# Adding the residual of four token tiles by identity products on TensorE, in the tail of a mixer and MoE layer

## The chip, the cores and the metric

The kernel runs on one core of a Trainium2 chip. The metric is the device time of one execution in microseconds (us); the median of several executions counts.

## The reference, cut to what matters

The layer has a mixing sub-layer and a mixture of experts over 640 tokens of 1024 channels. The tail, with which this case deals, is the last residual add and the final norm:

```python
def rmsnorm(x, g):
    xf = x.astype(jnp.float32)
    r = xf * lax.rsqrt(jnp.mean(xf * xf, axis=-1, keepdims=True) + EPS)
    return (r * g.astype(jnp.float32)).astype(x.dtype)
...
    xn = rmsnorm(x, norm_ffn_g) * (1 + sc2) + sh2
    x = x + g2 * hier_moe(xn, w_rg, b_rg, w_re, b_re, w1, w3, w2)
    return x, s_f, s_b
...
    y_prompt = rmsnorm(xp, final_norm_g)
    y_sample = rmsnorm(xs, final_norm_g)
```

Each token goes to two of 32 experts, so its final row is the residual row plus two result rows, and then the norm.

## The kernel before

The tokens lie in five tiles of 128. The experts run one after the other; the result rows of all but the last are scattered to memory (`expert_out_rows`), while those of the last stay on the chip in `last_y`. When the rows are all out, SyncE reads for each tile `t` the two row sets back into `got[t]`, 1 MB a tile; the residual rows come back into `x` a little earlier by another pair of transfers (`x1_back`). TensorE sums a tile in two PSUM banks, one for each half of its columns: `last_rows` picks the rows of the last expert by a selection matrix of 64 partitions, and `sum_rows` adds rows by a product with the identity. VectorE adds the two row sets of `got[t]` (`row_sum`), for tiles 0 to 2 also the residual, and TensorE then adds that sum. ScalarE squares the sum from PSUM for the norm, VectorE scales it (`final_norm`), and SyncE stores the tile. Tile 4 uses the banks of tile 0, so it starts on TensorE when tile 0 is scaled (`out_ready`).

Of the kernel before, what the change touches and what calls it, by code (L numbers as in the profile page):

```python
# [19 lines left out]
EXPERTS = 32  # L20
# [22 lines left out]
MOD_TURNS = ((4, 5), (6,), (7,), (8,), (9,))  # L43
LATE_MODS = (10, 11)
LATE_AT = (96, 64)
PE_RESIDUAL = 3
ROW_MODS = (4, 5, 6, 7, 8, 9)
ROW_TURNS = {1: 0, 3: 1}

# [29 lines left out]
ALU = mybir.AluOpType  # L79
# [59 lines left out]
def layer(nc, a, y_prompt, y_sample, new_f, new_b):  # L139
# [8 lines left out]
    with ExitStack() as ctx:  # L148
        def sb(name, shape, dt=F32):
            return ctx.enter_context(nc.sbuf_tensor(name, shape, dt))  # L150

        def sem(name):
            return ctx.enter_context(nc.semaphore(name))
# [24 lines left out]
        x = sb("x", [P, NT, D])  # L178
# [99 lines left out]
        def tagged(t, j):  # L278
# [90 lines left out]
        xe_mm, xe_ready, gu_mm, silu_done, hid_done, ht_mm, ht_ready, down_mm, y_ev = (sem(n) for n in (  # L369
            "xe_mm", "xe_ready", "gu_mm", "silu_done", "hid_done", "ht_mm", "ht_ready", "down_mm", "y_ev"))  # L370
# [3 lines left out]
        y_all, ov_step, x1_out, x1_back = sem("y_all"), sem("ov_step"), [sem(f"x1_out{n}") for n in range(3)], sem("x1_back")  # L374
        got_in = [sem(f"got_in{t}") for t in range(NT)]
        x2_mm, x2_dve = sem("x2_mm"), sem("x2_dve")
# [130 lines left out]
        def sum_bank(t, half):  # L507

            return bank[(2 * t + half) % 8]
# [669 lines left out]
        def _(pe):  # L1179
# [522 lines left out]
            def sum_rows(t, rows_, first, last_, halves=(0, 1)):  # L1702

                for half in halves:
                    for n, r in enumerate(rows_):
                        ins = pe.matmul(sum_bank(t, half)[:, :], ident, r[:, SL * half:SL * half + SL],  # L1706
                                        start=(first and n == 0), stop=(last_ and n == len(rows_) - 1))
                    if last_:
                        ins.then_inc(x2_mm, 1)

            def last_rows(t, first, last_):

                for half in range(2):
                    part_ = slice(BLK * half, BLK * half + BLK)
                    pe.matmul(sum_bank(t, half)[:, :], from_last[part_, t, :], last_y[part_, :], start=first, stop=last_)

            pe.wait_ge(x1_back, 16 * 2)
            pe.wait_ge(last_ready, 1)
            pe.wait_ge(y_ev, EXPERTS)
            for t in range(4):  # L1720
                if t == PE_RESIDUAL:
                    sum_rows(t, (x[:, t, :],), True, False)
                last_rows(t, t != PE_RESIDUAL, False)
            for t in range(3):
                pe.wait_ge(x2_dve, t + 1)
                sum_rows(t, (got[t][:, 0, :],), False, True)
            t = NT - 1
# [13 lines left out]
        def _(dve):  # L1741
            steps = [0]

            def then(ins):

                steps[0] += 1
                ins.then_inc(step, 1)
                dve.wait_ge(step, steps[0])

            def tt(out, in0, in1, op):  # L1750
                return dve.tensor_tensor(out, in0, in1, op)  # L1751
# [115 lines left out]
            for n in range(2 * (NT - 1)):  # L1867
                dst = (q, kk)[n // (NT - 1)]
                t = n % (NT - 1) + 1
# [452 lines left out]
            def row_sum(t):  # L2322

                dve.wait_ge(got_in[t], 16)
                a_, b_ = got[t][:, 0, :], got[t][:, 1, :]
                if t == PE_RESIDUAL:
                    tt(a_, a_, b_, ALU.add).then_inc(x2_dve, 1)
                    return
                if t == 0:
                    dve.wait_ge(x1_back, 16 * 2)  # L2330
                then(tt(a_, a_, b_, ALU.add))
                tt(a_, a_, x[:, t, :], ALU.add).then_inc(x2_dve, 1)

            def last_half(t):

# [6 lines left out]
            def final_norm(t):  # L2342
# [5 lines left out]
                for half in range(2):  # L2348
# [3 lines left out]
                                             in1=g_fin[:, cols], op0=ALU.mult, op1=ALU.mult).then_inc(out_ready, 1)  # L2352

            row_sum(0)
            row_sum(1)
            final_norm(0)
            row_sum(2)
            final_norm(1)
            row_sum(3)
# [31 lines left out]
```

## Time and profile before

| what | value |
|---|---|
| time, median of 3 runs | 655.53 us (654.91 to 659.09) |
| the profiled execution's own time | 655.16 us |
| its span in the trace | 652.7 us |
| TensorE busy | 595.6 us, 91% of the span |
| VectorE busy | 323.7 us, 50% |
| ScalarE busy | 154.0 us, 24% |
| DMA queue q1 | 166.33 MB, 65.5% of 16 engines' span |

The span is what the trace covers of one execution. The busy shares are averages over the whole layer; the change acts in the last 30 us of it, so the tail is read from its own rows: start and length of the pieces, and what each waited for.

### The profile page before, as it was taken

What the parts mean: (1) busy time and instruction counts of PE and PEld (TensorE: products, weight loads), DVE (VectorE), ACT (ScalarE), POOL (GpSimd) and SP (SyncE); (2) the same over time, 40 slices, a digit from 0 to 9 for tenths busy, and PEclk for the clock granted to TensorE, in tenths of its full rate; (3) what the DMA queues carried; (4) which work ended last, traced back from release to release, by engine and by line L of the source; (5) the groups of instructions that cost most, each with busy time, mean ns of one, the idle gap of its engine ahead of it and who ended that gap; (6) DMA issues with size and microseconds to landing.
All of it is one profiled execution on the core that took longest, in us unless ns stands there. A gap on an engine that the chain in (4) does not pass through costs nothing.

```text
span 652.7 us, 9020 instructions
## 1 busy us (share of the span) xinstructions
PE 595.6 (91%) x3679; PEld 424.8 (65%) x3679; DVE 323.7 (50%) x650; ACT 154.0 (24%) x298; POOL 154.7 (24%) x125
## 2 busy tenths in 40 slices
PE   3799999999999999999999798999999878887875
PEld 3569999988888876744788696555555434444421
DVE  1443117816070326736977864455456655254347
ACT  5234532113223213346221111101101000100123
POOL 0041642333432300013620111222212211111200
PEclk9989999999999999999999889999999998899999
DMA  7985640753303059987961989999999999999984
GB/s 268 386 320 194 219 162 1 264 193 124 113 17 130 0 176 372 382 296 273 340 215 75 390 316 381 416 419 417 420 418 415 421 419 414 422 419 416 402 346 175
DMA packets 53452, 188.42 MB, mean 289 GB/s; under 512 B 6000, under 2 KB 6184, under 8 KB 42272
## 3 DMA queue, kind: packets, MB, share of 16 engines
q1 hardware_dynamic: 45176, 166.33, 65.5%
q0 software_dynamic: 7264, 18.86, 7.7%
q10 hardware_dynamic: 968, 2.63, 1.1%
q8 instruction: 30, 0.49, 0.3%
q14 instruction: 14, 0.11, 0.0%
HBM read 172.28 MB, written 21.79 MB: 297 GB/s over the span
## 4 chain that ended last, share of the span: by engine, by line
PE 72%; DMA 16%; DVE 6%; SPq 2%; ACT 2%; issue 1%; DVEq 0%; POOLq 0%; ACTq 0%
DMA ring<-in_w_up_e 12%; PE bank L1227 12%; PE bank L1228 11%; PE bank L1229 11%; PE bank L1581 10%; PE bank L1601 5%; PE bank L1443 3%; PE bank L1186 3%; SPq L564 2%; PE bank L1203 2%; PE bank L1526 2%; PE bank L1573 2%; DMA arena_cd<-expert_in_rows,idx 1%; PE bank L1463 1%; PE bank L1281 1%; PE bank L1706 1%
## 5 line engine op out<-in xcount | busy, mean ns | idle before, releaser
L1581 PE MATMUL bank<-ring,arena_ab 128*64 128x256 f32 x336 | 78.1, 386 | 12.4 <-DMA ring<-in_w_up_e 12.0
L753 POOL TENSOR_TENSOR w_lo<-ring,w_hi 128x1024 fp32r<-128x1024 f32 x25 | 61.3, 2453 | 109.8 <-ACT w_hi L940 109.8
L1585 PE MATMUL bank<-ring,arena_ab 128*64 128x256 f32 x336 | 78.1, 386 | 0.0
L1581 PEld LDWEIGHTS bank<-ring,arena_ab 128*64 128x64 f32 x336 | 45.9, 139 | 45.7 <-DMA ring<-in_w_up_e 18.0
L1751 DVE TENSOR_TENSOR arena_ab<-arena_ab,bank 64x256 f32<-64x256 f32 x32 | 19.4, 607 | 104.8 <-ACT arena_ab L1123 104.7
L1227 PE MATMUL bank<-arena_ab_r,w_hi 128*128 128x320 f32 x192 | 61.6, 321 | 3.7 <-DVE xn_lo L1751 3.6
L1227 PE MATMUL bank<-w_hi,arena_ab_r 128*128 128x512 f32 x160 | 63.3, 396 | 0.0
L1228 PE MATMUL bank<-w_lo,arena_ab_r 128*128 128x512 f32 x160 | 62.9, 393 | 0.0
L1229 PE MATMUL bank<-w_hi,xn_lo 128*128 128x512 f32 x160 | 62.8, 392 | 0.0
L861 POOL DMA_INDIRECT expert_out_rows<-arena_ab,row_out x31 | 31.5, 1016 | 129.7 <-DVE arena_ab L1751 123.9
L1228 PE MATMUL bank<-xn_lo,w_hi 128*128 128x320 f32 x192 | 59.4, 310 | 0.0
L1229 PE MATMUL bank<-arena_ab_r,w_lo 128*128 128x320 f32 x192 | 59.2, 308 | 0.0
L1123 ACT ACTIVATE arena_ab<-bank 64x256 f32<-64x256 f32 x32 | 12.0, 375 | 192.6 <-PE bank L1585 192.6
L940 ACT ACTIVATE w_hi<-ring 128x1024 fp32r<-128x1024 f32 x25 | 26.5, 1061 | 114.1 <-PE bank L1229 114.1
L1585 PEld LDWEIGHTS bank<-ring,arena_ab 128*64 128x64 f32 x336 | 45.9, 139 | 0.0
L1601 PE MATMUL bank<-ring,arena_ab 128*64 128x512 f32 x168 | 40.7, 605 | 0.7 <-ACT arena_ab L1127 0.7
L1227 PEld LDWEIGHTS bank<-arena_ab_r,w_hi 128*128 128x128 f32 x192 | 36.4, 190 | 6.8 <-issue 5.0
L1229 PEld LDWEIGHTS bank<-arena_ab_r,w_lo 128*128 128x128 f32 x192 | 36.6, 191 | 0.0
L1228 PEld LDWEIGHTS bank<-xn_lo,w_hi 128*128 128x128 f32 x192 | 36.5, 190 | 0.0
L1229 PEld LDWEIGHTS bank<-w_hi,xn_lo 128*128 128x128 f32 x160 | 30.0, 188 | 7.2
L1228 PEld LDWEIGHTS bank<-w_lo,arena_ab_r 128*128 128x128 f32 x160 | 30.1, 188 | 6.7
L1227 PEld LDWEIGHTS bank<-w_hi,arena_ab_r 128*128 128x128 f32 x160 | 30.1, 188 | 6.6
(319 smaller groups left out, 1111.6 us busy)
## 6 DMA issues: line engine op xcount, KB each, us to landing
ring<-in_w_ada SPq DMA_DIRECT2D x11, 2048.0 KB, 12.6
ring<-in_w_down_e SPq DMA_DIRECT2D x21, 1024.0 KB, 23.9
ring<-in_w_gate_e SPq DMA_DIRECT2D x21, 1024.0 KB, 21.0
ring<-in_w_up_e SPq DMA_DIRECT2D x21, 1024.0 KB, 23.9
ring<-in_w_in SPq DMA_DIRECT2D x6, 2048.0 KB, 8.4
arena_ab<-in_w_down_e SPq DMA_DIRECT2D x15, 512.0 KB, 24.8
expert_out_rows<-ring SPq DMA_DIRECT2D x1, 5120.0 KB, 21.8
x<-in_w_gate_e SPq DMA_DIRECT2D x5, 1024.0 KB, 25.9
```

Source lines behind the costliest of these rows:

```text
L753: pool.tensor_tensor(as_piece(w_lo[p_ % 2], p_), piece_of(w, p_), as_piece(w_hi[p_ % 2], p_), ALU.subtract).then_inc(w_lo_ready, 1)
L861: pool.indirect_dma_start(half_rows, bass.IndirectOffsetOnAxis(ap=column, axis=0), ysb[:, p_, :], None, bounds_check=2 * 2 * TOK - 1, oob_ ...
L940: act.activation(as_piece(w_hi[piece % 2], piece), piece_of(w, piece), ACT.Copy).then_inc(w_hi_ready, 1)
L1186: last = pe.matmul(out[32 * j:32 * j + 32, :], cs[:, kt, :], w[:, kt, :], start=(kt < 4), stop=(kt >= 4))
L1227: pe.matmul(out, lhs[0], rhs[0], start=start, stop=False)
L1228: pe.matmul(out, lhs[0], rhs[1], start=False, stop=False)
L1229: return pe.matmul(out, lhs[1], rhs[0], start=False, stop=stop)
L1443: last = pe.matmul(bank[n % 4][:, :], lhs, w[:, kt, :], start=(kt == 0), stop=(kt == KT - 1))
L1581: pe.matmul(bank[2 + p_][0:BLK, 0:DE], lhs, w_gate(s)[:, kt, :], start=(kt == 0), stop=(kt == KT - 1))
L1585: last = pe.matmul(bank[2 + p_][BLK:2 * BLK, 0:DE], lhs, up_rows(s, kt), start=(kt == 0), stop=(kt == KT - 1))
L1601: last = pe.matmul(bank[6 + p_][BLK * half:BLK * half + BLK, :], hidT[:, p_, c, :], down_half(s, c, half), start=(c == 0), stop=(c == 1))
L1751: return dve.tensor_tensor(out, in0, in1, op)
```

## The change

For tiles 0 to 3 alike, the residual is added by `sum_rows` on TensorE as the first product into the banks, ahead of all `last_rows`. VectorE only adds the two result rows. The wait for the last expert's rows (`y_ev`) stands in two steps, since the banks of tile 3 are those in which the last two experts' results lay.

```diff
-PE_RESIDUAL = 3
...
             pe.wait_ge(x1_back, 16 * 2)
             pe.wait_ge(last_ready, 1)
-            pe.wait_ge(y_ev, EXPERTS)
+            pe.wait_ge(y_ev, EXPERTS - 1)
             for t in range(4):
-                if t == PE_RESIDUAL:
-                    sum_rows(t, (x[:, t, :],), True, False)
-                last_rows(t, t != PE_RESIDUAL, False)
+                if t == 3:
+                    pe.wait_ge(y_ev, EXPERTS)
+                sum_rows(t, (x[:, t, :],), True, False)
+            for t in range(4):
+                last_rows(t, False, False)
             for t in range(3):
                 pe.wait_ge(x2_dve, t + 1)
                 sum_rows(t, (got[t][:, 0, :],), False, True)
...
                 dve.wait_ge(got_in[t], 16)
                 a_, b_ = got[t][:, 0, :], got[t][:, 1, :]
-                if t == PE_RESIDUAL:
-                    tt(a_, a_, b_, ALU.add).then_inc(x2_dve, 1)
-                    return
-                if t == 0:
-                    dve.wait_ge(x1_back, 16 * 2)
-                then(tt(a_, a_, b_, ALU.add))
-                tt(a_, a_, x[:, t, :], ALU.add).then_inc(x2_dve, 1)
+                tt(a_, a_, b_, ALU.add).then_inc(x2_dve, 1)
```

## Rows read from the trace of the kernel before

**Rows 1.** Timeline of the tail, TensorE: start us, us, instruction, [idle before <- releaser].

```profile
624.84 2.85 PE L1715 MATMUL bank<-arena_ab,arena_cd 64*128 64x512 f32 x12 [1.79 <-DMA x<-residual_rows]
...
627.62 1.98 PE L1706 MATMUL bank<-x,kept 128*128 128x512 f32 x4
...
629.53 1.13 PE L1715 MATMUL bank<-arena_ab,arena_cd 64*128 64x512 f32 x4
...
631.43 1.99 PE L1706 MATMUL bank<-ring,kept 128*128 128x512 f32 x4 [0.77 <-DVE ring L1751]
```

**Rows 2.** Chain that ended last, in the tail: start us, us, what.

```profile
634.86 1.41 DVE ring L2351 x2
636.26 1.14 DVE ring L1751
637.41 0.02 issue
637.43 1.24 DVE ring L1751
...
638.71 3.70 PE bank L1706 x8
```

## The prediction

> In the tail two queues hold each other. TensorE fills the banks from 624.84, when the residual has landed, until 630.66, and at 631.43 it starts tile 0's sum, 0.77 us after running dry, when VectorE's second add is done [rows 1]. Tile 0 is scaled by 636.27; only then does VectorE add tile 2's rows, in two adds, and TensorE takes tile 2 at 638.71 and stays busy into tile 4 [rows 2].
>
> The change removes one add per tile from VectorE and puts 12 more records on TensorE. Eight such records in a row took 3.70 us, so 12 cost about 5.2 us after allowing for the end of the pipeline [rows 2]. They can't start before the residual lands at 624.84, since TensorE waited for that transfer and not for the last expert [rows 1]; the split wait therefore brings nothing. One switch between the two kinds of product falls away, some 0.3 us. TensorE is thus free for tile 0's sum at about 635.5 in place of 631.43, 4.1 us later, although VectorE's single add would be done near 630.1. Tile 0 took 4.84 us from that sum to the end of its scaling [rows 1, 2], so it ends near 640.35. Tile 2 then needs one add instead of two, 1.2 us in place of 2.45 [rows 2], and TensorE takes it at about 641.6 in place of 638.71. Behind it the order of work is unchanged, so the end moves by 4.1 - 1.2 = 2.9 us.
>
> The strongest way to the other side: the residual lands some 5 us earlier than in this trace, so that the 12 records hide in the wait for the result rows; then two adds of 1.2 us leave the chain and the time is about 653.1 us.
>
> I predict 658.4 us, with a range of 656.3 to 660.4. Chances: faster by over 1% 0.02, within 1% 0.92, slower by over 1% 0.06.

## The result and the profile after

The kernel takes 658.79 us after the change (median of 22 runs, 656.97 to 662.40) and 656.73 us before it (22 runs). The ratio is 1.0044 with a 95% interval of 1.0028 to 1.0061: slower by 2.9 us (1.8 to 4.0), which is 0.0044 of 656.73 us. The two medians are 2.06 us apart, which lies in that interval.

The timeline of the changed kernel's tail shows where TensorE is (start us, us, instruction, [idle before <- releaser]). L1600 is the last expert's product, L1705 `sum_rows`, L1714 `last_rows`, L1752 an add on VectorE. Each row stands for x records, and a record is one matrix instruction: a product on 512 columns shows as two of them.

```profile
624.31 1.94 PE L1600 MATMUL bank<-ring,arena_ab 128*64 128x512 f32 x8 [0.37 <-ACT arena_ab L1126]
...
628.12 7.13 PE L1705 MATMUL bank<-x,kept 128*128 128x512 f32 x16 [1.87 <-DMA x<-residual_rows]
...
631.63 1.23 DVE L1752 TENSOR_TENSOR ring<-ring 128x1024 f32<-128x1024 f32 x1 [4.65 <-DMA ring<-expert_out_rows]
...
635.18 3.70 PE L1714 MATMUL bank<-arena_ab,arena_cd 64*128 64x512 f32 x16
...
638.81 3.70 PE L1705 MATMUL bank<-ring,kept 128*128 128x512 f32 x8
```

The row at 628.12 answers to the first two of [rows 1]: TensorE still waits for the residual's transfer, and all sixteen residual records now stand ahead of the rest. (The row at 635.18 is `last_rows`, and the row at 638.81 is the sums of tiles 0 and 1.) VectorE has the sum of tile 0's result rows at 632.86 (631.63 + 1.23), but the product that uses it starts at 638.81, 5.95 us later. Before, that product waited for VectorE (0.77 us, [rows 1]); now it waits for TensorE's own queue, and the row has no bracket at all, since the engine never stood idle ahead of it.

The chain that ended last, from there on (start us, us, what):

```profile
638.88 1.93 PE bank L1705 x4
...
642.24 1.41 DVE ring L2346 x2
643.65 1.14 DVE ring L1752
644.79 0.04 issue
644.83 5.40 PE bank L1705 x8
```

This answers to [rows 2]. VectorE scales tile 0 (L2346), and behind that it needs one add of 1.14 us, where two adds stood before. The eight records that start with tile 2's sum are the same work as before, but took 5.40 us instead of 3.70. The windows of the same trace give the reason (first the stretch, then busy time of each engine; PEclk is the granted clock as a share of full speed):

```profile
core 0: us, PE busy (x) PEld busy (x) DVE busy (x) ACT busy (x) POOL busy (x), PEclk, DMA share, GB/s
642.30:644.80 2.50, 0.21 (x1) 0.00 (x0) 2.50 (x4) 0.94 (x4) 0.00 (x0) 1.00 0.12 48
644.80:648.00 3.20, 3.17 (x5) 1.36 (x6) 2.81 (x5) 0.89 (x3) 0.00 (x0) 0.58 0.43 174
```

TensorE hardly worked for 2.5 us, and then got 0.58 of its clock, as a mean over records at the full and at half the clock. So this trace holds two candidates for the loss: the queue ahead of tile 0's sum, and the half clock behind the wait for tile 2. It also holds a third difference that is neither: the last expert's product starts at 624.31 in it and at 621.11 in the trace before, though nothing ahead of that point was changed. These are two rows of the timeline before; the second is tile 2's sum, with its wait:

```profile
621.11 1.94 PE L1601 MATMUL bank<-ring,arena_ab 128*64 128x512 f32 x8 [0.37 <-ACT arena_ab L1127]
...
638.71 1.98 PE L1706 MATMUL bank<-ring,kept 128*128 128x512 f32 x4 [2.90 <-DVE ring L1751]
```

In further traces of the kernel before it starts at 620.64 and 621.14, in the variants below between 621.05 and 622.60. Spans of single traces are therefore not compared; the tail is counted from that product.

### The profile page after: what moved, and what is told of

It is laid out like the page before. It is cut to its first block, busy times and chain, and to the rows that moved or that the text cites. A ratio compares the mean times of both kernels' runs of the same rounds, so it can differ in the third digit from the quotient of the medians.

```text
span 660.5 us, 9040 instructions
## 1 busy us (share of the span) xinstructions
PE 604.3 (91%) x3691; PEld 430.3 (65%) x3691; DVE 320.3 (48%) x647; ACT 154.0 (23%) x298; POOL 154.6 (23%) x125
## 4 chain that ended last, share of the span: by engine, by line
PE 72%; DMA 16%; DVE 5%; SPq 3%; ACT 2%; issue 1%; DVEq 0%; POOLq 0%; ACTq 0%
DMA ring<-in_w_up_e 12%; PE bank L1226 12%; PE bank L1227 11%; PE bank L1228 11%; PE bank L1580 9%; PE bank L1600 5%; PE bank L1442 3%; PE bank L1185 3%; PE bank L1705 2%; DMA x<-residual_rows 2%; SPq L563 2%; PE bank L1202 2%; PE bank L1525 2%; PE bank L1572 2%; PE bank L1462 1%; DMA arena_cd<-expert_in_rows,idx 1%
## 5 line engine op out<-in xcount | busy, mean ns | idle before, releaser
L1580 PE MATMUL bank<-ring,arena_ab 128*64 128x256 f32 x336 | 76.4, 380 | 14.2 <-DMA ring<-in_w_up_e 13.8
L1584 PE MATMUL bank<-ring,arena_ab 128*64 128x256 f32 x336 | 76.5, 381 | 0.0
L1580 PEld LDWEIGHTS bank<-ring,arena_ab 128*64 128x64 f32 x336 | 45.1, 137 | 46.9 <-DMA ring<-in_w_up_e 20.2
L1752 DVE TENSOR_TENSOR arena_ab<-arena_ab,bank 64x256 f32<-64x256 f32 x32 | 19.5, 608 | 105.2 <-ACT arena_ab L1122 105.2
L1584 PEld LDWEIGHTS bank<-ring,arena_ab 128*64 128x64 f32 x336 | 45.1, 137 | 0.0
L1600 PE MATMUL bank<-ring,arena_ab 128*64 128x512 f32 x168 | 40.7, 605 | 0.7 <-ACT arena_ab L1126 0.7
```

Of the source, the lines that this page charges most:

```text
L1580: pe.matmul(bank[2 + p_][0:BLK, 0:DE], lhs, w_gate(s)[:, kt, :], start=(kt == 0), stop=(kt == KT - 1))
L1584: last = pe.matmul(bank[2 + p_][BLK:2 * BLK, 0:DE], lhs, up_rows(s, kt), start=(kt == 0), stop=(kt == KT - 1))
L1600: last = pe.matmul(bank[6 + p_][BLK * half:BLK * half + BLK, :], hidT[:, p_, c, :], down_half(s, c, half), start=(c == 0), stop=(c == 1))
```

## The experiments

Two theories were tried. The queue theory: 12 more records on TensorE delay tile 0's sum, and with it everything behind. The clock theory: what costs is TensorE's half clock after its wait for tile 2. Each edit but the last is made to the changed kernel, and the ratios are to the kernel before in 35 runs beside them (median 656.70 us).

**VectorE's saving alone.** TensorE without the residual products of tiles 0 to 2:

```diff
                 if t == 3:
                     pe.wait_ge(y_ev, EXPERTS)
-                sum_rows(t, (x[:, t, :],), True, False)
+                    sum_rows(t, (x[:, t, :],), True, False)
             for t in range(4):
-                last_rows(t, False, False)
+                last_rows(t, t != 3, False)
```

> VectorE as in the changed kernel (one add a tile), TensorE without the residual products of tiles 0 to 2; their residual is left out of the sum, so this is the saving on VectorE alone. Queue theory (the time is lost because 12 more records stand on TensorE ahead of tile 0's sum): tile 0's sum starts some 5.8 us after the residual landed (6.6 before, 10.7 changed), tile 2's at 11.9 (13.9 before, 16.7 changed), end 2.0 us before that of the kernel before, ratio to it 0.997. Clock theory (the time is lost because TensorE waits longer for tile 2's rows and then runs at half clock for 3 us, as in the trace of the changed kernel): TensorE waits here about as long ahead of tile 2 (2.5 us), so the half clock shows again, costs 1.7 us, and the ratio is about 1.000.

Measured: 654.72 us (12 runs), ratio to the kernel before 0.9970 (0.9948 to 0.9992). The chain of this run:

```profile
624.79 1.98 PE bank L1705 x4
626.77 3.63 PE bank L1714 x16
630.41 1.93 PE bank L1705 x4
...
635.17 1.14 DVE ring L1752
636.31 0.04 issue
636.35 5.40 PE bank L1705 x8
```

Tile 0's sum starts 5.6 us after TensorE's first product, tile 2's 11.6 us after it. (One change between the two kinds of product is saved in it too, an estimated 0.2 us: in the changed kernel 16 records 0.43 us apart make 6.88 us, and the other kind started 7.06 us after the first of them.) The half clock is in this trace too (5.40 us), and yet the kernel is faster than the one before. The clock theory forecast 1.000; the interval leaves that out.

**TensorE's cost alone.** TensorE as changed, VectorE with its two adds back:

```diff
-                tt(a_, a_, b_, ALU.add).then_inc(x2_dve, 1)
+                if t == 3:
+                    tt(a_, a_, b_, ALU.add).then_inc(x2_dve, 1)
+                    return
+                if t == 0:
+                    dve.wait_ge(x1_back, 16 * 2)
+                then(tt(a_, a_, b_, ALU.add))
+                tt(a_, a_, x[:, t, :], ALU.add).then_inc(x2_dve, 1)
```

> TensorE as in the changed kernel (residual products of all four tiles), VectorE as before (two adds for tiles 0 to 2); the residual of tiles 0 to 2 is counted twice, so this is the cost on TensorE alone. Queue theory: tile 0's sum 10.7 us after the residual landed, as in the changed kernel; tile 2's at 18.0, as the two adds come back behind tile 0's scaling; end 4.1 us behind the kernel before, ratio 1.006, or 1.009 where the clock also halves. Clock theory: nothing of it comes from the queue, so without a half clock in the tail the ratio is 1.000, with it 1.003.

Measured: 660.11 us (12 runs), ratio 1.0058 (1.0033 to 1.0083). Its chain:

```profile
626.19 7.13 PE bank L1705 x16
633.33 3.63 PE bank L1714 x16
636.96 1.93 PE bank L1705 x4
...
641.73 1.14 DVE ring L1752
...
644.17 5.40 PE bank L1705 x8
```

Tile 0's sum starts 10.8 us after the first product, tile 2's 18.0 us after it, as the queue theory had it. The clock theory's 1.003 for a trace with the half clock is just below the interval, the queue theory's 1.006 in its middle. The two halves alone, -0.30% and +0.58%, add up to less than the +0.44% of both together. The intervals are too wide to show this, but the tails in the table below have the same gap (-2.1 and +4.1 against +2.9 us), and it has a likely reason: with VectorE's saving alone tile 0's sum starts 1.0 us earlier than before (5.6 us after the first product, 6.6 before), while in the changed kernel the queue sets that sum, and only the add saved ahead of tile 2 counts.

**The residual's landing.** Tile 4's residual gets its own semaphore, so that the products of tiles 0 to 3 don't wait for it:

```diff
-            sp.dma_start(x[:, 4, :], kept_rows[:, 4, :]).then_inc(x1_back, 16)
+            sp.dma_start(x[:, 4, :], kept_rows[:, 4, :]).then_inc(kept_in, 16)
...
-            pe.wait_ge(x1_back, 16 * 2)
+            pe.wait_ge(x1_back, 16)
...
             pe.wait_ge(out_ready, 2)
+            pe.wait_ge(kept_in, 32)
```

> The changed kernel, but TensorE's products on tiles 0 to 3 no longer wait for the residual of tile 4, which lands last: it has its own semaphore, waited for ahead of tile 4's product. All work is kept. Queue theory: TensorE starts the products when the last expert's product is done, some 1.2 to 1.8 us earlier, and every later step of the tail moves by that: tile 0's sum at about 9.2 us after tile 4's residual landed in place of 10.7; ratio to the kernel before about 1.002 in place of 1.0044. Clock theory: TensorE's wait ahead of tile 2 is as long as in the changed kernel, so the half clock stays and the end too, apart from the shift.

Measured: 659.07 us (12 runs), ratio 1.0037 (1.0013 to 1.0060). The time can't tell 1.002 from 1.0044 and is inconclusive. Its timeline is not:

```profile
622.60 1.94 PE L1600 MATMUL bank<-ring,arena_ab 128*64 128x512 f32 x8 [0.37 <-ACT arena_ab L1126]
...
625.01 7.13 PE L1705 MATMUL bank<-x,kept 128*128 128x512 f32 x16 [0.47 <-DMA x<-residual_rows]
...
635.71 3.70 PE L1705 MATMUL bank<-ring,kept 128*128 128x512 f32 x8
```

TensorE waited 0.47 us for the residual in place of 1.87 us, and tile 0's sum starts 13.1 us after the last expert's product (L1600) in place of 14.5 us (638.81 - 624.31). 1.4 us less wait moved it by 1.4 us. The half clock stays (tile 2's eight records take 5.40 us), so this run doesn't tell the two theories apart; it shows that the residual's transfer holds the start of the queue.

**The same work in another order.** TensorE prepares and sums tiles 0 and 1 first, then prepares tiles 2 and 3 and sums tile 2. The wait for the last expert's rows stands in one piece again:

```diff
-            for t in range(4):
-                if t == 3:
-                    pe.wait_ge(y_ev, EXPERTS)
-                sum_rows(t, (x[:, t, :],), True, False)
-            for t in range(4):
-                last_rows(t, False, False)
-            for t in range(3):
-                pe.wait_ge(x2_dve, t + 1)
-                sum_rows(t, (got[t][:, 0, :],), False, True)
+            pe.wait_ge(y_ev, EXPERTS)
+            for pair_ in ((0, 1), (2, 3)):
+                for t in pair_:
+                    sum_rows(t, (x[:, t, :],), True, False)
+                for t in pair_:
+                    last_rows(t, False, False)
+                for t in pair_[:2 if pair_[0] == 0 else 1]:
+                    pe.wait_ge(x2_dve, t + 1)
+                    sum_rows(t, (got[t][:, 0, :],), False, True)
```

> The changed kernel with TensorE's work in another order and nothing else: residual and last-expert products of tiles 0 and 1, then the sums of tiles 0 and 1, then the products of tiles 2 and 3, then the sum of tile 2. Queue theory: the four tiles' products no longer stand ahead of tile 0's sum, which starts about 5.6 us after the residual landed (10.7 in the changed kernel); tile 2's sum starts at about 14.7 (16.7), now set by TensorE and not by VectorE; end about 0.8 us behind the kernel before and 2.1 us ahead of the changed one, ratio 1.001. TensorE hardly waits ahead of tile 2, so no half clock there by either theory; the clock theory alone forecasts the time of the kernel before.

Measured: 655.64 us (12 runs), ratio 0.9983 (0.9959 to 1.0007), clear of the changed kernel's interval. Its chain:

```profile
624.91 5.40 PE bank L1705 x8
630.30 1.92 PE bank L1714 x8
632.22 7.06 PE bank L1705 x16
639.28 1.92 PE bank L1714 x8
641.20 3.63 PE bank L1705 x8
```

TensorE is busy from the first product to the last, so this order has no wait for tile 2. The half clock came all the same, here in the first eight records (5.40 us) after a wait of 1.92 us for the residual. Tile 0's sum starts 7.3 us after the first product, or 5.6 without that half clock, as forecast. The forecast of 1.001 lies just outside the interval; the kernel was a little faster than the queue alone has it. Its runs also had a higher granted clock, as a mean over the whole execution: 0.980 against 0.977 in the runs of the kernel before. That may be part of the reason, which is not shown. By its time alone this run fits the clock theory too, as 1.000 lies in the interval; against that theory, its trace had lost the same 1.70 us to the half clock as that of the changed kernel.

**The kernel before, twice more.** No edit; two more traces of the same kernel.

> The kernel before, unchanged, for a second trace of its tail. In the first one TensorE ran tile 2's sum and the products behind it (eight records) in 3.70 us at the full clock; in the changed kernel and in the three variants that keep its wait ahead of tile 2 the same eight took 5.40 us, with half the clock in part of them. If the half clock comes and goes in either kernel, it shows here too (5.40 us) and drops out of the comparison, so that the 2.9 us are the queue alone. If the change brings the half clock, this trace has 3.70 us again.

> The same once more, since a state that comes and goes is not read from one trace: 5.40 us for the eight records in at least one of the two if it belongs to both kernels, 3.70 us in both if the change brings it.

Measured: 653.82 us and 656.24 us, one run each. The chain where tile 2's sum starts, in the first:

```profile
637.77 3.70 PE bank L1706 x8
641.47 0.62 PE bank L1731
```

and in the second:

```profile
638.70 5.40 PE bank L1706 x8
644.09 0.62 PE bank L1731
```

The same kernel ran these eight records at the full clock in one execution and partly at half in the other. The half clock belongs to the kernel before as well.

**All traces side by side.** From the start of the last expert's product to the span's end, and the same with 1.70 us (5.40 - 3.70) taken off where eight records took 5.40 us; each row is one trace:

| kernel | last expert's product, us | span, us | tail, us | without the half clock, us | against before, us |
|---|---|---|---|---|---|
| before, first trace | 621.11 | 652.7 | 31.59 | 31.59 | |
| before, second | 620.64 | 651.8 | 31.16 | 31.16 | -0.4 |
| before, third | 621.14 | 654.4 | 33.26 | 31.56 | 0.0 |
| changed | 624.31 | 660.5 | 36.19 | 34.49 | +2.9 |
| VectorE's saving alone | 621.07 | 652.3 | 31.23 | 29.53 | -2.1 |
| TensorE's cost alone | 622.49 | 659.9 | 37.41 | 35.71 | +4.1 |
| tile 4's residual not waited for | 622.60 | 657.4 | 34.80 | 33.10 | +1.5 |
| two tiles at a time | 621.05 | 655.1 | 34.05 | 32.35 | +0.8 |

With the half clock out, the last column is what the queue theory forecast for each: 2.9, -2.0, 4.1, between 1.1 and 1.7 (2.9 less 1.2 to 1.8), and 0.8.

## Why the prediction was right, and where it fell short

The main cause of the measured 2.9 us is TensorE's queue ahead of tile 0's sum. The residual products of tiles 0 to 2 add 12 records (matrix instructions, two for each product on 512 columns) there, and they can't start until the residual has landed. In the trace of the changed kernel tile 0's sum starts 10.69 us after TensorE's first product (638.81 - 628.12), against 6.59 us before (631.43 - 624.84): 4.1 us later. With VectorE's adds as they were and TensorE's products added to them (the residual of tiles 0 to 2 is then counted twice), the kernel took 660.11 us, a ratio of 1.0058 to the one before; with VectorE's adds of the residual taken away and no products in their place (it is then missing) it took 654.72 us, 0.9970. With the same work on both engines and only TensorE's order changed, so that two tiles and not four stand ahead of tile 0's sum, it took 655.64 us in place of 658.79, although the half clock stood in its trace as well. From the queue alone, that order was expected 0.8 us above the kernel before; it came out 1.1 us below it (ratio 0.9983, 0.9959 to 1.0007), and the reason for that gap is not shown.

Point by point:

- *TensorE is free for tile 0's sum 4.1 us later.* It held: forecast 10.66 us after the first product, measured 10.69.
- *The split wait for the last expert brings nothing.* It held: TensorE waited 1.87 us for the residual's transfer, and when only the residual of tiles 0 to 3 was waited for, 0.47 us was left and the tail (from the last expert's product to the end) was 1.4 us shorter in its trace; the time of that run, 659.07 us, is too uncertain to show it.
- *Tile 0 takes 4.84 us from its sum to the end of its scaling, and tile 2 then needs one add.* It held: 638.81 to 643.65, and tile 2's sum 16.71 us after the first product against a forecast of 16.8. Of the 4.1 us, 1.2 us come back here.
- *Behind tile 2 the order of work is unchanged, so the end moves by 2.9 us.* The order was unchanged, but not the time of the work. In the trace of the changed kernel the eight records from tile 2's sum on took 5.40 us in place of 3.70, as TensorE had half its clock in part of them, and its tail is 4.6 us longer than that of the trace before from which the forecast was made (36.19 against 31.59), not 2.9. This step took the duration from one trace, and the clock behind it comes and goes. Two more traces of the unchanged kernel had 3.70 us and 5.40 us, so the change did not create the half clock. With it taken out, the tails differ by 2.9 us.
- *If the residual landed some 5 us earlier, the time would be about 653.1 us.* It was not tried at that size. The nearest runs point the same way: with the 12 records left out the kernel took 654.72 us, and 1.4 us less wait for the residual gave 1.4 us back in the tail.

The total agrees with the measured ratio if the half clock falls on both kernels about equally often. That is likely and not shown: it stood in one of three traces before, and in all five of the changed kernel and its four variants. But a full 1.7 us in every run of the changed kernel and in none of the kernel before would make 4.6 us, and the interval of the time ends at 4.0. And the clock granted as a mean over the whole execution, in which a loss of 1.70 us in every run would be some 0.003, is not lower after the change: 0.978 in its 22 runs, 0.977 in 35 runs of the kernel before. That mean covers every stage, though, and not the tail alone.

That the absolute forecast of 658.4 us lies so near the measured 658.79 is in part luck. It was 2.9 us on top of 655.53, the median of three runs of the kernel before; over 22 runs that median is 656.73, 1.2 us higher, and the two medians differ by 2.06 us. What bears on the mechanism is the 2.9 us of the ratio, with its interval of 1.8 to 4.0.

## What to carry to other kernels

Work moved to an engine that "waits anyway" is free only if it fits between the landing of its input and the next product that something waits for: here there were 0.77 us of idle ahead of tile 0's sum for 5.2 us of new records. The other idle, 2.9 us ahead of tile 2, lay behind that product, and the order of the instruction queue, not the amount of work, decided whether it could be used. And compare tails from a common event, with each group of records at the same clock, before a difference between two traces is put down to a change.

## What the runs showed of the hardware

TensorE's clock fell to half after short waits, in some executions and not in others of the same kernel. Eight records of 512 columns took 3.70 us or 5.40 us. The fall came after waits of 1.92, 2.30, 2.32 (two traces), 2.90 and 3.58 us; it did not come after 2.79 and 2.90 us in two traces of the kernel before, nor after 1.87 us in the changed one. The length of the wait alone did not tell which. The windows of the slower trace of the kernel before show the full clock granted in the wait itself, and less in the work behind it:

```profile
core 0: us, PE busy (x) PEld busy (x) DVE busy (x) ACT busy (x) POOL busy (x), PEclk, DMA share, GB/s
635.80:638.60 2.80, 0.00 (x0) 0.00 (x0) 2.77 (x4) 0.69 (x2) 0.00 (x0) 1.00 0.92 370
638.70:641.90 3.20, 3.20 (x6) 1.44 (x7) 2.77 (x5) 1.58 (x5) 0.00 (x0) 0.72 0.15 60
```

The Trainium skill, page "TensorE: Matmul & The Clock Gate", section "Part 1: The HAM clock gate", has two levels, 2.4 GHz and half of that, set by how busy the engine has been, and says of how many products run at the lower level before the clock rises that "it's run-variable". The traces agree with the two levels: in the changed kernel the records behind the wait start 0.86 us apart (weight loads at 645.39 and 646.25) against 0.43 us ahead of it (629.08 and 629.51). They agree that it varies, too: the kernel before had the lower level here in one execution of three.

Products on 64 partitions cost half as much here as those on 128: in the changed kernel 16 records of `last_rows` took 3.70 us and 16 of `sum_rows` 7.13 us. `last_rows` puts its two products of a tile on the two halves of the partitions, and for tile 4, where they stand on lines of their own, the trace shows the two start 0.01 us apart (650.16 and 650.17). So the residual by identity products, on all 128 partitions, is the dearer part of what stands ahead of tile 0's sum. The Trainium skill, page "TensorEngine Tiling (Array Packing)", section "Theoretical Speedup", gives up to twice the speed where a dimension is at most 64; the trace agrees with 1.93 (7.13 / 3.70).
